# Attention stage: the extra projection issued as four matmuls in each of two iterations, in place of two in each of four

## The edit

The eight matmuls of each extra projection are issued as two parts of four, in two successive iterations, in place of four parts of two in four. The projections still begin at iterations 0 and 7 of the block. The next block's query projection begins one iteration earlier (4, was 5), and so does the first of the two key-value parts (11, was 12).

```diff
--- before.py
+++ after.py
@@ -631,7 +631,7 @@
 NITEM = 8 * NQ
 LA = 2
 VW = 66
-Q_AT, TR_AT, KV_AT, Z_AT = 5, 13, (12, 14), (0, 7)
+Q_AT, TR_AT, KV_AT, Z_AT = 4, 13, (11, 14), (0, 7)
@@ -805,9 +805,9 @@
                 pe.wait_ge(S["m_free"], turn["z", qi, i] - 2)
             pe.wait_ge(S["ld_wzz%d" % (qi % 2)], 16 * (qi // 2 + 1))
             pe.wait_ge(S["ld_zh%d" % (c % 2)], 16 * (c // 2 + 1))
-        for k in range(2 * part, 2 * part + 2):
+        for k in range(4 * part, 4 * part + 4):
             o = pe.matmul(side("z", qi, i)[:, :], lhsT=T["wzz"][qi % 2][:, i, k, :], rhs=T["zh"][c % 2][:, k, :], start=(k == 0), stop=(k == 7))
-        if part == 3:
+        if part == 1:
             o.then_inc(S["m_side"], 1)
@@ -869,7 +869,7 @@
             z_part(qi, 0, 0)
         values(n)
         for i in range(2):
-            if p > 0 and p - Z_AT[i] in range(4):
+            if p > 0 and p - Z_AT[i] in range(2):
                 z_part(qi, i, p - Z_AT[i])
         if ("q", qi + 1) in turn and p == Q_AT:
             q_proj(qi + 1)
```

## The program it belongs to

```python
proj = jnp.einsum('bld,dc->blc', h, w_in[l])
u_ssm, z_ssm, c_q, c_kv, k_rope, z_mla, q_mem, z_mem, gate_logits = split_columns(proj)
...
s = jnp.einsum('bqhd,bkhd->bhqk', qn, k_nope) + jnp.einsum('bqhr,bkr->bhqk', qr, k_rope)
p = jax.nn.softmax(s.astype(jnp.float32) * scale, axis=-1).astype(v.dtype)
return jnp.einsum('bhqk,bkhd->bqhd', p, v)
```

## Where the time went without the edit

| | before |
|---|---|
| median of 3 runs | 2551.33 us (2548.37 to 2551.51) |
| profiled execution, its own time | 2550.43 us |
| profiled execution, span of its slowest core (core 5) | 2548.9 us |
| spans of the 8 cores | 2530.4 to 2548.9 us |
| mean granted TensorE clock of core 5 | 0.914 |
| PE busy | 2049.1 us (80%) |
| ACT busy | 1470.6 us (58%) |
| DVE busy | 1141.3 us (45%) |
| extra projection `z`, first and last matmul start | 577.5 and 1640.0 us |

### One profiled run, no edit

The page is one execution under the profiler, slowest core; times in us unless marked ns, Lnnn a source line. Parts: engine busy times, 40 slices in busy tenths (PEclk is TensorE's granted clock), DMA queues, the critical chain, the costliest instruction groups (busy, mean ns, idle before and its releaser), DMA issues. The chain is left out here.

```text
span 2548.9 us, 49264 instructions; the slowest of 8 cores (2530.4 to 2548.9 us)
## 1 busy us (share of the span) xinstructions
PE 2049.1 (80%) x17408; PEld 1117.0 (44%) x17408; DVE 1141.3 (45%) x1731; ACT 1470.6 (58%) x1805; POOL 618.7 (24%) x410
## 2 busy tenths in 40 slices
PE   0324334559999999999999999788599999999997
PEld 0212112225555555555555555466244444444443
DVE  4634776553333333333343333276445445544532
ACT  1012111209999999999999999777334333433321
POOL 0042999000000000000000000187033333333332
PEclk9657666769999999999999999999799999999998
DMA  7099233233333345633343433251844654564443
GB/s 128 1 134 128 76 98 99 83 69 77 76 75 85 65 92 113 134 82 98 86 107 90 106 81 83 73 170 39 260 132 117 153 141 111 150 153 132 113 96 70
DMA packets 312172, 266.01 MB, mean 104 GB/s; under 512 B 207952, under 2 KB 239440, under 8 KB 307152
## 3 DMA queue, kind: packets, MB, share of 16 engines
q1 hardware_dynamic: 224832, 199.68, 28.6%
q0 software_dynamic: 64528, 59.15, 15.2%
q10 hardware_dynamic: 22576, 4.03, 0.9%
HBM read 229.17 MB, written 95.40 MB: 127 GB/s over the span
## 5 line engine op out<-in xcount | busy, mean ns | idle before, releaser
L889 ACT ACTIVATE PTp<-psa 128x1024 bf16<-128x1024 f32 x1024 | 1014.3, 1022 | 53.9 <-PE psa L832 5.3
L832 PE MATMUL psa<-QT,KT 96*128 96x512 bf16 x2048 | 611.7, 380 | 34.5 <-ACT PTp L889 21.4
L843 PEld LDWEIGHTS psa<-VA,PTp 128*128 128x128 bf16 x8192 | 385.4, 97 | 247.9 <-issue 4.0
L843 PE MATMUL psa<-VA,PTp 128*128 128x65 bf16 x8192 | 416.6, 193 | 1.9 <-issue 1.3
L1485 PE MATMUL psa<-c_hT,wg 128*128 128x512 bf16 x1536 | 364.6, 381 | 8.9 <-DMA wg<-wsc 8.4
L809 PE MATMUL psa<-zh,wzz 128*128 128x512 bf16 x1024 | 305.8, 380 | 0.0
L1312 ACT ACTIVATE gth<-psa,bgh 128x512 f32<-128x512 f32 x192 | 131.9, 687 | 299.3 <-PE psa L1485 299.3
L938 DVE CAST zo<-psa 128x512 bf16<-128x512 f32 x128 | 88.6, 692 | 422.0 <-PE psa L809 422.0
L832 PEld LDWEIGHTS psa<-QT,KT 96*128 96x128 bf16 x2048 | 161.1, 97 | 205.7 <-issue 99.0
L1485 PEld LDWEIGHTS psa<-c_hT,wg 128*128 128x128 bf16 x1536 | 149.2, 98 | 190.4 <-issue 16.3
L592 PE MATMUL psa<-ident_b,hb 128*128 128x128 bf16 x256 | 29.6, 287 | 234.1 <-DVE hT L540 169.9
(11 more groups left out here) (220 smaller groups left out, 2454.7 us busy)
## 6 DMA issues: line engine op xcount, KB each, us to landing
wg<-wsc SPq DMA_DIRECT2D x192, 256.0 KB, 2.6
wzz<-wsc SPq DMA_DIRECT2D x64, 512.0 KB, 4.3
xt<-x SPq DMA_DIRECT2D x32, 512.0 KB, 5.6
zsc<-zo SPq DMA_DIRECT2D x64, 256.0 KB, 2.8
out<-x POOLq DMA_DIRECT2D x32, 512.0 KB, 4.1
out<-ot POOLq DMA_DIRECT2D x32, 512.0 KB, 6.5
zT<-zsc SPq DMA_DIRECT2D x24, 512.0 KB, 8.4
wsc<-w_in POOLq DMA_DIRECT2D x40, 256.0 KB, 4.9
```

Source lines behind the costliest of these rows:

```text
L832: o = pe.matmul(PS[2 * (n % 2) + i][:, :], lhsT=T["KT"][h % 2][0:96, kt * 128:(kt + 1) * 128], rhs=T["QT"][qi % 2][0:96, :], start=True, s ...
L843: o = pe.matmul(PS[4 + qi % 2][:, q * 65:(q + 1) * 65], lhsT=T["PTp"][n % 3][:, i * 512 + q * 128:i * 512 + (q + 1) * 128], rhs=T["VA"][h ...
L889: act.activation(out=T["PTp"][n % 3][:], in_=T["PSP"][n % 2][:, :], func=AF.Exp, scale=scale).then_inc(S["m_p"], 1)
```

## A guess before measuring

ScalarE's exponentials were taken to bound the attention stage. Each projection group would idle ScalarE 1.04 us in place of 0.42, 1.24 us more a block, 79 us over 64 blocks, giving 2628 us, range 2595 to 2648 us.

## Timing with the edit

The kernel now needs 3.6% more time.

The changed kernel is slower: the ratio to the kernel before is 1.0361, with a 95% interval of 1.0341 to 1.0381. On 2549.85 us (median of 4 runs before, 2546.11 to 2551.51) that is 2642 us, 92 us more. Two executions of the changed kernel were slowed on one die (2864.4 and 2901.7 us) and are left out here; the others took 2640.17 to 2642.16 us. The profiled execution took 2641.78 us, with spans of 2620.0 to 2640.2 us over the cores; its mean granted clock on core 5 was 0.916, against 0.914 before.

A forecast was written before the change was run, and what follows sets the result against it.

The forecast's parts named there:

- ScalarE sets the pace with 0.99 us for an exponential, and TensorE its idle time: Attention stage: 1024 exponentials of 0.99 us back to back set the pace; TensorE decides ScalarE's 53.9 us of idle time.
- A long iteration lasts 1.54 us: Attention block: an iteration with four projection matmuls takes 0.44 + 0.24 + 0.86 = 1.54 us, 0.55 too much.
- The lead absorbs some 0.06 us: Two score buffers between TensorE and ScalarE: TensorE's small head start takes up some 0.06 us of a projection group's excess.
- The two iterations freed cannot return the loss, since ScalarE does not run faster than 0.99 us: Projection groups in attention: iterations relieved of projection matmuls win back none of the 1.24 us added to each block.
- The sum of TensorE's work as the way to the other side: In a block, were the lead deeper: TensorE's 16.15 us against ScalarE's 15.85, about 30 us faster, 2520 us; chance 0.05.
- Moving the turns changes little: Query and key-value turns in the attention block: moved, they remain single iterations of about 1.1 us and change little.

## Looking back

### Why the prediction was right, and where it was not

The prediction was 2628 us, slower by 79 us; measured were 2642 us, slower by 92 us, inside the range of 2595 to 2648. **The main cause is the one it named: an iteration of TensorE that lasts longer than ScalarE's exponential starves ScalarE, and the time is not made up.** ScalarE's idle time ahead of the exponentials went from 53.9 to 150.9 us. With the grouping alone changed, and the query and key-value turns left where they were, the kernel took 71 us more.

A plain iteration is one with score and value matmuls alone; a long one holds four projection matmuls as well. Why the time is not made up is shown by the traces: scores, exponential and the next scores in the same buffer take 0.75 + 1.02 + 0.15 = 1.92 us, and with two buffers no two successive iterations take less than 1.91 us together in any of them. The four iterations of a projection took 4 x 1.11 = 4.44 us before, and now take 1.54 + 1.54 for the long ones and 0.68 + 1.24 = 1.92 for two plain ones, 5.00 us in all. That is 0.56 us for each of 128 projections, 72 us, where 71 (65 to 77) were measured.

- *ScalarE sets the pace with 0.99 us for an exponential, and TensorE its idle time.* Half right. TensorE's long iterations do set ScalarE's idle time: 129.2 of the 150.9 us ended with a score matmul. But 0.99 us is busy time divided by the count, and no pace. Exponentials start 0.92 us apart where their scores are there, and in plain iterations the loop allows one in 0.96 us.
- *A long iteration lasts 1.54 us.* Right: 1.54 us from scores to scores, with 0.52 us of idle ScalarE behind it.
- *The lead absorbs some 0.06 us.* Not shown as such, and it drops out of the sum, which subtracts it on both sides. Where a single plain iteration stands ahead of a group, the gap behind its first long iteration was 0.40 or 0.41 us in place of 0.52; behind two plain ones nothing was absorbed.
- *The two iterations freed cannot return the loss, since ScalarE does not run faster than 0.99 us.* The outcome is right, the reason is not: it is the loop through the two buffers that holds two plain iterations at 1.92 us. That 1.92 lies so near 2 x 0.99 = 1.98 was luck for the sum. Nor does it hold for every plain iteration, and this the prediction did not see: directly behind a long iteration a plain one lasts 0.68 us and leaves a lead of some 0.28 us (half of 1.92, less 0.68) to the iteration after it, and to that alone. With one plain iteration put between the two long ones the loss was 42 us; with two between, 87 us. Some 29 us of what the one plain iteration gains against the changed kernel is the spacing; the rest fits the query and key-value turns, which then fall in iterations that would have waited anyway.
- *The sum of TensorE's work as the way to the other side.* It fell. With all eight matmuls in one iteration, the same work in all, the kernel was 119 us slower than before. The working behind it has a slip as well: 8 x 1.11 + 3 x 1.1 + 5 x 0.81 is 16.23 us, not 16.15, and 0.13 of the 0.81 us are waiting, not work.
- *Moving the turns changes little.* The turns are the short projections of the next block's queries and of keys and values, two of which begin one iteration earlier. This step failed. Alone, the moves cost 17 us (12 to 21), about a fifth of the loss. The prediction took an iteration of 1.11 us to cost the same wherever it stands. Before, the query turn stood between two single plain iterations: 0.81 + 1.11 = 1.92 us, just what the loop takes, so that it cost nothing. Moved by one, the turn stands right behind a projection, and two plain iterations come together, the second of which waits for ScalarE. By the traces about two thirds of the cost falls to the query turn and a third to the key-value turn (12.5 and 6.6 us).

So the sum came near by two errors of opposite sign: the grouping was put at 79 us and alone measured 71, because two plain iterations were counted at 1.98 us instead of 1.92 (0.06 us x 128 = 8 us), and the moves were put at nothing and alone measured 17.

The account can be tested on all the runs. An estimate that steps through the 1024 iterations with times from the traces alone gives 75 us for the grouping, 16 for the moves and 87 for both; measured were 71, 17 and 92. For all eight matmuls in one iteration, and for one and two plain iterations between the long ones, it gives 120, 38 and 87 us; measured were 119, 42 and 87. Its times are 0.68 us for a plain iteration and 0.86 more for four projection matmuls, 0.43 more for the query, 1.10 or 0.90 for an iteration with a key-value part and 1.02 for one with a transposition, the three parts of the loop, and 0.92 between exponentials. No run changed the number of score buffers, so what a third one would bring is not shown.

### What to carry to other kernels

Where two engines hand work to each other through two buffers, measure one round of the loop (producer, consumer and both hand-overs) and count the producer's time over two successive iterations against it: a long one next to a short one may cost nothing, two long ones side by side pay in full, and two short ones in a row waste the second. Extra work is therefore spread in pieces no longer than the slack that the loop leaves, and where it has to be lumped, the lumps alternate with plain iterations. Before moving a small piece "to make room", look at what its old neighbours were. And busy time divided by a count is not a pace: read the time from start to start.

### What the runs showed of the hardware that was not expected

A plain iteration of TensorE (two score matmuls of 512 columns, eight of 65) takes 0.68 us when nothing is waited for; the 0.81 us of the trace before held 0.13 us of waiting that the timeline does not print. From the end of an exponential to the start of the score matmul that it releases 0.15 us pass, and from the start of a pair of score matmuls to the start of their exponential 0.75 us. These fixed times and the exponential's 1.02 us make the loop of 1.92 us, where the score matmuls themselves step on after 0.43 us. Two exponentials of 128x1024 start as little as 0.92 us apart, while the record of each lasts 1.02 us.
